# Gate and up by another form of seven products, with products copied within PSUM, and a new order of loads in the first merge

### Which function is being tuned?

```python
h = rms_norm(x, norm_mix[l])
proj = h @ w_in[l]          # split into b_a, c_a, u_a, u_p, q_x, g_a, g_p, g_x
# y_a (short conv), y_p (pooling), y_x (attention into the memory)
merged = sigmoid(g_a) * y_a + sigmoid(g_p) * y_p + sigmoid(g_x) * y_x
x = x + merged @ w_out[l]
h = rms_norm(x, norm_ffn[l])
x = x + (silu(h @ w_gate[l]) * (h @ w_up[l])) @ w_down[l]   # D_MODEL 1024, D_FF 2816
return rms_norm(x, norm_final)
```

### Which lines change?

Gate and up take Winograd's form of the seven products. It needs four sums of weight blocks and four of token blocks, and products P1, P6 and P7 are accumulated in one PSUM bank. P1 is needed by itself as well: ScalarE copies it from its bank to another one, and TensorE adds P6 there (a first matmul without `start`). ScalarE takes a copy of P5 and one of P1+P6 out to SBUF; VectorE makes the two halves of "up" (`up 1`, `up 2`) with one addition each, and ScalarE's silu reads gate straight from two PSUM banks in one operation. P4, the last product of a chunk, is issued in the next chunk, behind its P1 and P5. The six banks 0 to 5 serve two chunks by turns; the output projection tiles between take banks 6 and 7 and sit inside a chunk, behind P5. "Down" of a half opens on the first eight chunks before the last P4. In the first merge the two loads of later rows are issued behind the completed transposition of the two rows before them, where they stood ahead of it. Some loads of residual rows for "down" wait for less, since other scratch tiles are used. The core of the diff:

```diff
 # TensorE
-            prod("M4", bC, ws(512), xh(1, 1), True)
-            room(("guD", hf, c), 1, bD)
-            prod("M5", bD, ws(1536), sums("11+12"), True)
-            room(("guA", hf, c), 1, bA)
-            prod("M1", bA, we(1024), sums("11+22"), True)
-            pe.wait_ge(*at("M4+M5", hf, c))
-            prod("M3", bD, ws(1024), xh(0, 0), False)
-            pe.wait_ge(*at("M4 kept", hf, c))
-            prod("M2", bC, ws(0), sums("21+22"), False, ("used", s))
-            pe.wait_ge(*at("M1-M4-M5", hf, c))
-            prod("M7", bA, we(512), xh(0, 1), True)
-            pe.wait_ge(*at("M3+M5 kept", hf, c))
-            prod("M6", bD, we(0), xh(1, 0), False)
+            product("P1", hf, c, bA, ws(0), x_plain(0, 0), True)
+            room(("guY", hf, c), 1, bY)
+            product("P5", hf, c, bY, we(0), sums("S1"), True)
+            if c >= 1:
+                last_product(hf, c - 1)      # waits for "up 2" of c - 1, then P4
+            between()
+
+            banks.put(("guC", hf, c), bC, 1)
+            pe.wait_ge(*at("P1 copied", hf, c))
+            product("P6", hf, c, bC, ws(1024), sums("S2"), False)
+            product("P2", hf, c, bA, ws(512), x_plain(0, 1), False)
+            pe.wait_ge(*at("P5 kept", hf, c))
+            product("P3", hf, c, bY, ws(1536), x_plain(1, 0), False, ("used", s))
+            pe.wait_ge(*at("P1+P6 kept", hf, c))
+            product("P7", hf, c, bC, we(512), sums("S3"), False)
...
             if i == 0:
                 pe.wait_ge(*at("w_down"))
+                pe.wait_ge(*at("act", hf, 7))
+                group(b, range(8)).then_inc(*done("down_ps", ("down opened", hf)))
+                last_product(hf, NF - 1)
                 pe.wait_ge(*at("act", hf, NF - 3))
-                group(b, range(NF - 2)).then_inc(*done("down_ps", ("down begun", hf)))
+                group(b, range(8, NF - 2)).then_inc(*done("down_ps", ("down begun", hf)))
 # ScalarE
-            fn(T2[:, R], bank(banks.base[("guC", hf, c)]), AF.Silu, scale=-1.0).then_inc(
-                *done("ffn_act", ("silu 1", hf, c), ("emptied", ("guC", hf, c))))
-            fn(T2[:, L], T3[:, L], AF.Silu).then_inc(*done("ffn_act", ("silu", hf, c)))
+            fn(out[:, 0:TM], of(("guA", hf, c)), AF.Silu).then_inc(
+                *done("ffn_act", ("silu", hf, c), ("emptied", ("guA", hf, c)), ("emptied", ("guC", hf, c))))
...
+            fn(bank(banks.base[("guC", hf, c)]), bank(banks.base[("guA", hf, c)]), AF.Copy).then_inc(
+                *done("ffn_act", ("P1 copied", hf, c)))
+            act.wait_ge(*at("P5", hf, c))
...
+            fn(kept[:, L], bank(banks.base[("guY", hf, c)]), AF.Copy).then_inc(*done("ffn_act", ("P5 kept", hf, c)))
+            if c >= 1:
                 silu(hf, c - 1)
+            act.wait_ge(*at("P6", hf, c))
...
+            fn(kept[:, R], bank(banks.base[("guC", hf, c)]), AF.Copy).then_inc(*done("ffn_act", ("P1+P6 kept", hf, c)))
 # VectorE: sums of weight blocks, products, order within a chunk
-            tt(wx[c % 2][:, 0:1024], w[:, 0, :], w[:, 1, :], ALU.add).then_inc(*done("sum_dve", ("w sums a", hf, c)))
-            tt(wx[c % 2][:, 1024:1536], rg(s, 0, 512), rg(s, 1536, 2048), ALU.add)
-            tt(rg(s, 512, 1536).rearrange("p (a b) -> p a b", a=2), quads[:, 0:4:2, :], quads[:, 1:4:2, :],
-               ALU.subtract).then_inc(*done("sum_dve", ("w sums", hf, c)))
+            tt(wx[c % 2][:, 0:1024].rearrange("p (a b) -> p a b", a=2), quads[:, 2:4, :], quads[:, 0:4:2, :],
+               ALU.subtract).then_inc(*done("sum_dve", ("w T1 T3", hf, c)))
+            tt(rg(s, 1024, 1536), rg(s, 1536, 2048), wx[c % 2][:, 0:512], ALU.subtract).then_inc(
+                *done("sum_dve", ("w T2", hf, c)))
+            tt(wx[c % 2][:, 1024:1536], rg(s, 512, 1024), rg(s, 1024, 1536), ALU.subtract).then_inc(
+                *done("sum_dve", ("w sums", hf, c)))
...
-            tt(T[q4][:, R], bank(b + 2), T[q4][:, L], ALU.add).then_inc(*done("ffn_dve", ("M4+M5", hf, c)))
-            tt(T[q5][:, L], bank(b), T[q4][:, R], ALU.subtract).then_inc(*done("ffn_dve", ("M1-M4-M5", hf, c)))
-            tt(T[q3][:, 0:1024].rearrange("p (a b) -> p a b", a=2), bank(b, 2).rearrange("p (a b) -> p a b", a=2),
-               T[q5][:, L].unsqueeze(1).broadcast_to((P, 2, 512)), ALU.add).then_inc(
-                *done("ffn_dve", ("M1-M4-M5+M7", hf, c), ("emptied", ("guA", hf, c))))
-            tt(T[q1][:, R], bank(b + 2), T[q3][:, R], ALU.add).then_inc(
-                *done("ffn_dve", ("M6 added", hf, c), ("emptied", ("guD", hf, c))))
+            tt(T[up][:, L], bank(banks.base[("guY", hf, c)]), T[kept][:, R], ALU.add).then_inc(
+                *done("ffn_dve", ("up 1", hf, c), ("emptied", ("guY", hf, c))))
+            tt(T[up][:, R], bank(banks.base[("guC", hf, c)]), T[kept][:, L], ALU.add).then_inc(
+                *done("ffn_dve", ("up 2", hf, c)))
...
+                up_2(hf, c - 1)
             if c + 1 < NF:
                 w_sum_a(hf, c + 1)
...
+                w_sum_b(hf, c + 1)
             if c >= 1:
                 activated(hf, c - 1)
             elif hf == 1:
                 last_norm(0, NT - 1)
...
+            up_1(hf, c)
 # the DMA queue of SyncE, first merge
             if j in (2, 3, 5, 6):
-                for n in range(2):
-                    i = {2: 0, 3: 2, 5: 4, 6: 6}[j] + n
-                    if i + 4 < NT:
-                        load_b(i + 4)
+                first = {2: 0, 3: 2, 5: 4, 6: 6}[j]
+                for i in (first, first + 1):
                     sp.wait_ge(*at("b normed", i))
                     if i >= 1:
                         sp.wait_ge(*at("h", 1, i - 1))
                     transpose(("h", 1, i), HB[:, :, i * P:(i + 1) * P])
+                if first < 4:
+                    sp.wait_ge(*at("h", 1, first + 1))
+                    for i in (first + 4, first + 5):
+                        load_b(i)
```

More of the change, by code:

```diff
@@ L38 @@
 WD = (4, 5, 6, 8, 9, 10, 12, 13, 14, 16, 17)
-XS = ("11+22", "21+22", "11+12")
+XS = ("S1", "S2", "S3")
 class Steps:
@@ L181 @@
 PLACE, BEFORE = ring_places()
-ROLES = ((0, 1, 2, 3, 4, 5, 6), (0, 3, 4, 5, 6, 1, 2))
+ROLES = ((0, 1, 5, 4, 6), (0, 5, 1, 4, 6))
 def emit(nc, known):
@@ L339, in roles @@
         r = ROLES[hf]
-        return r[:3] + r[3 + 2 * (c % 2):5 + 2 * (c % 2)]
+        return (r[0],) + r[1 + 2 * (c % 2):3 + 2 * (c % 2)]
     L, R = slice(0, 512), slice(512, 1024)
@@ L481, in o_tile @@
         def o_tile(hf, i):
-            b = room(("o", hf, i), 2)
+            b = room(("o", hf, i), 2, 6 if hf else None)
             for q in range(4):
@@ L489, in o_tile, with product, x_plain, last_product @@
                 *done("o_ps", ("o", hf, i), *([("used", ("wo", hf, q)) for q in range(4)] if i == NT - 1 else [])))
[L491 to L500, removed]
+        def product(name, hf, c, bk, w, x, first, *used):
+            ins = None
+            for k in range(4):
+                ins = engine.matmul(bank(bk), w(k), x(k), start=first and k == 0, stop=k == 3, skip_group_check=True)
+            ins.then_inc(*done("gu_ps", (name, hf, c), *used))
+        def x_plain(tk, kh):
+            return lambda k: HA[:, kh * 4 + k, TOK0 + tk * 512:TOK0 + (tk + 1) * 512]
+        def last_product(hf, c):
+            pe.wait_ge(*at("up 2", hf, c))
+            product("P4", hf, c, banks.base[("guC", hf, c)], lambda k: wx[c % 2][:, 1024 + k * P:1024 + (k + 1) * P],
+                    x_plain(1, 1), False)
+        def gate_up(hf, c, between):
+            s, e_, b = ("gu", hf, c), wx[c % 2], 3 * (c % 2)
+            bA, bC, bY = b, b + 1, b + 2
             def ws(o):
@@ L509, in sums @@
                 return lambda k: ring[:, PLACE[("xs", n)], k * 512:(k + 1) * 512]
-            def xh(tk, kh):
-                return lambda k: HA[:, kh * 4 + k, TOK0 + tk * 512:TOK0 + (tk + 1) * 512]
-            room(("guC", hf, c), 1, bC)
+            room(("guA", hf, c), 1, bA)
             pe.wait_ge(*at("w sums", hf, c))
             pe.wait_ge(*at("x sums", hf, 3))
-            prod("M4", bC, ws(512), xh(1, 1), True)
-            room(("guD", hf, c), 1, bD)
-            prod("M5", bD, ws(1536), sums("11+12"), True)
-            room(("guA", hf, c), 1, bA)
-            prod("M1", bA, we(1024), sums("11+22"), True)
-            pe.wait_ge(*at("M4+M5", hf, c))
-            prod("M3", bD, ws(1024), xh(0, 0), False)
-            pe.wait_ge(*at("M4 kept", hf, c))
-            prod("M2", bC, ws(0), sums("21+22"), False, ("used", s))
-            pe.wait_ge(*at("M1-M4-M5", hf, c))
-            prod("M7", bA, we(512), xh(0, 1), True)
-            pe.wait_ge(*at("M3+M5 kept", hf, c))
-            prod("M6", bD, we(0), xh(1, 0), False)
+            product("P1", hf, c, bA, ws(0), x_plain(0, 0), True)
[12 more added lines that the diff above has]
+            product("P7", hf, c, bC, we(512), sums("S3"), False)
         def down(hf, i):
@@ L632, in tensor @@
             for c in range(NF):
```

(140 more changed lines are left out.)

### What did one profiled run look like?

One profiled execution on the slowest core, in us unless ns is written; L12 is line 12 of the kernel. 1 busy time (PEld: TensorE's weight loads), 2 busy tenths in 40 slices (PEclk: granted clock), 3 DMA queues, 4 the chain that ended last, 5 costly groups with the idle time before them and its releaser, 6 DMA issues.

```text
span 1130.7 us, 15160 instructions; the slowest of 8 cores (1117.6 to 1130.7 us)
## 1 busy us (share of the span) xinstructions
PE 1093.1 (97%) x5398; PEld 522.4 (46%) x5398; DVE 694.1 (61%) x830; ACT 345.5 (31%) x616; POOL 79.1 (7%) x153
## 2 busy tenths in 40 slices
PE   7999999997999999999999999999999999999998
PEld 3666555453544444444444444444444434444444
DVE  5544464562765655654357586698856478998323
ACT  5434334323212223331221132133334133333211
POOL 2100100100011010001001010210000000000000
PEclk9999999998999999999999999999999999999999
DMA  9999892688488989365025268499859435410232
GB/s 247 172 198 164 122 212 66 94 144 136 75 140 212 254 172 173 66 138 112 1 56 112 38 113 222 133 167 173 162 142 268 130 75 85 84 19 1 84 109 106
DMA packets 78921, 146.38 MB, mean 129 GB/s; under 512 B 46571, under 2 KB 46571, under 8 KB 78592
## 3 DMA queue, kind: packets, MB, share of 16 engines
q0 software_dynamic: 21456, 77.64, 40.7%
q1 hardware_dynamic: 57392, 67.78, 22.4%
HBM read 185.27 MB, written 23.07 MB: 184 GB/s over the span
## 4 chain that ended last, share of the span: by engine, by line
PE 86%; DVE 6%; DMA 4%; issue 3%; ACT 1%; DVEq 0%; SPq 0%; ACTq 0%
PE ps L357 65%; PE ps L499 20%; DVE tmp L944 4%; DMA arena<-hb 3%; DMA arena<-x 1%; DVE tmp L1015 1%; ACT tmp L645 1%; PE ps L370 0%; DVEq L78 0%; ACT tmp L703 0%; DVE hb L947 0%; DVE smx L1045 0%; ACT hA L645 0%; DVE arena L944 0%; DVE tmp L1139 0%
## 5 line engine op out<-in xcount | busy, mean ns | idle before, releaser
L944 DVE TENSOR_TENSOR tmp<-ps,tmp 128x512 f32<-128x512 f32 (+3 forms) x242 | 223.6, 924 | 212.8 <-PE ps L357 179.4
L357 PE MATMUL ps<-arena,ring 128*128 128x512 bf16 (+1 forms) x1600 | 333.3, 368 | 7.8 <-ACT tmp L645 7.8
L645 ACT ACTIVATE tmp<-ps 128x512 f32<-128x512 f32 (+4 forms) x224 | 165.5, 758 | 475.0 <-PE ps L357 243.5
L357 PEld LDWEIGHTS ps<-arena,ring 128*128 128x128 bf16 x1600 | 157.0, 98 | 179.7 <-issue 11.9
L357 PE MATMUL ps<-hA,ring 128*128 128x512 bf16 (+4 forms) x1088 | 202.5, 344 | 3.0 <-ACT hA L645 2.5
L357 PE MATMUL ps<-arena 128*128 128x512 bf16 (+1 forms) x854 | 181.3, 374 | 0.0
L357 PEld LDWEIGHTS ps<-hA,ring 128*128 128x128 bf16 x1088 | 106.0, 98 | 93.4 <-issue 5.9
L357 PEld LDWEIGHTS ps<-arena 128*128 128x128 bf16 x854 | 83.6, 98 | 96.3
L499 PE MATMUL ps<-hA,ring 128*128 128x512 bf16 x352 | 90.5, 379 | 13.2 <-DVE tmp L944 10.9
L944 DVE TENSOR_TENSOR tmp<-tmp 128x1024 f32<-128x1024 f32 (+7 forms) x64 | 70.2, 1097 | 41.1 <-ACT tmp L645 36.1
L499 PE MATMUL ps<-ring 128*128 128x512 bf16 x352 | 90.9, 381 | 0.0
(11 more groups left out here) (88 smaller groups left out, 683.8 us busy)
## 6 DMA issues: line engine op xcount, KB each, us to landing
ring<-w_in POOLq DMA_DIRECT2D x48, 512.0 KB, 12.8
ring<-w_gate_up POOLq DMA_DIRECT2D x44, 512.0 KB, 6.1
arena<-x SPq DMA_DIRECT2D x32, 512.0 KB, 6.6
tmp<-x_scr SPq DMA_DIRECT2D x24, 512.0 KB, 4.6
x_scr<-arena SPq DMA_DIRECT2D x16, 512.0 KB, 4.3
out<-tmp SPq DMA_DIRECT2D x15, 512.0 KB, 3.0
arena<-w_down POOLq DMA_DIRECT2D x11, 512.0 KB, 28.7
ring<-w_kv POOLq DMA_DIRECT2D x8, 512.0 KB, 17.4
```

The source lines that it names most:

```text
L357: ins = engine.matmul(o, l, r, start=s0, stop=s1)
L645: return engine.activation(out=out, in_=in_, func=func, **kw)
L944: return engine.tensor_tensor(out=out, in0=in0, in1=in1, op=op)
```

### What were the times without the change?

| | |
|---|---|
| time, median of 3 runs | 1134.28 us (1133.84 to 1161.94) |
| profiled execution: its time, and its span | 1132.28 us, 1130.7 us |
| spans of the 8 cores | 1117.6 to 1130.7 us |
| TensorE matmuls busy | 1093.1 us, 97% of the span |
| VectorE busy | 694.1 us, 61% |
| ScalarE busy | 345.5 us, 31% |
| TensorE's share of the chain that ended last | 86%, of it 20% of the span in gate and up (L499) |
| VectorE's share of that chain | 6% |

### What did the forecast say?

The prediction took TensorE to bound the kernel, with its gaps as what can be won. From 1134 us it took 16 us for gate and up and 10 us for the first merge: 1108 us, range 1098 to 1119 us.

### Did it help?

Faster: a run takes 2.6% less time than it did.

The kernel after takes 0.9742 of the time before (95% interval 0.9714 to 0.9771): 1105.1 us where the kernel before took 1134 us, so about 29 us less. (Executions in which the cores of one die ran at a lower granted clock are left out of the ratio.) The profiled execution took 1105.11 us.

What follows compares the result with a forecast made beforehand.

Steps and rivals of the forecast that it cites:

- 16 us in gate and up: Gate and up: closing TensorE's gaps takes 17 us off, with a microsecond given back at the halves' edges, so 16.
- 10 us in the first merge: First merge: loads out of the transpositions' way win most of a half to all of 13 us, 10 us, from slow cores.
- 0.35 us a chunk: Gate and up: chunks start 6.42 us apart but need 6.1 us; about 0.35 us each, 15 us over 44 chunks.
- the wait of 2.23 us at the start of half 1: Start of half 1: TensorE's wait for weight sums, which the new order no longer puts behind the last norm.
- the microsecond that was forecast: Edges of the halves: a microsecond given back from the 17 us taken off.
- VectorE, which filled the old chunk: Gate and up: VectorE loses two PSUM readings and some weight sums, so TensorE should run without a gap.
- one product or more: Gate and up: the new waits all stand at least this far behind what they need, so TensorE runs without a gap.
- the difference between the cores, 13.1 us: First merge: core 3 ends 13.1 us before core 5, read as core 5's stall and the slow clock behind it.
- The way to the other side: First merge: last two loads arrive after 276.78 us, lengthening the stall by 10 us or more on every core; with gaps, 1144 us.
- its other half: Gate and up: the chain of ScalarE copies and P4's wait leave gaps as large as the old; part of the 1144 us case.

### Why was the prediction right?

**The time.** It forecast 1108 us, from 16 us in gate and up and 10 us in the first merge; measured were 1105 us, 17 us and 12 us. With the new products and the old order of loads the kernel took 0.9851 of the time before, and with the loads' new order as well 0.9742.

**Main cause, the first part: TensorE's gap in each chunk of gate and up, about 17 us.** The chunks stood 6.42 us apart and stand 6.04 us apart now, which is what their 28 matmuls take; 44 times 0.38 is 17 us. The prediction had 0.35 us a chunk, the distance of the starts less 28 times a matmul's share in "down", and so read the size from the right rows. Also right: the wait of 2.23 us at the start of half 1 is gone. The edges cost more than the microsecond that was forecast: the waits of the first chunks are now 1.66 and 0.50 us in half 0 and 0.70 and 0.44 us in half 1, 3.3 us together. The loads of residual rows, which now wait for less and which no run put back alone, have no visible part. From the first product of each half on, the gaps make 8.4 us a half, and the chunks that took longer than the rest (1.6 and 2.5 us over before, 0.8 and 1.6 us over after) bring that to about 9.2 and 9.3 us; the halves became 9.1 and 9.5 us shorter.

**The step that failed** is the reason given for that gap: "VectorE, which filled the old chunk, loses two of its PSUM readings and some of the weight sums, so TensorE should run without a gap". VectorE did not fill it. In nearly every old chunk it sat idle 0.53 us, until the product M5 was there, and TensorE then waited for VectorE to read that product out. With 0.55 us of VectorE's work a chunk taken out of the kernel before, the chunk stayed at 6.42 us. With VectorE's work kept and only two products exchanged on TensorE, so that two products instead of one stood between M5 and the one that adds to its bank (M3), the chunk fell to 6.24 us and the core without the stall of the first merge ended 8.6 us earlier. The gap was a chain: a product, its read-out from PSUM, the next product into that bank, 2.11 us from the first product's start to the last one's, with 1.72 us of matmuls inside. The prediction's other reason, that the new waits all stand "one product or more" behind what they need, is too weak as it was put, since M3 stood one product behind M5 as well. In the new form two stand between: P6 adds to a bank that ScalarE fills while P5 and P4 run. Where there is no P4 yet, in the first chunk of a half, P6 starts 1.05 and 0.98 us behind P5 and not 0.86 us (core 5). That the sum came out all the same is in part luck: the gap has one size whatever makes it, and the reason given did not tell that the new form would close it. The exchange of two products in the old kernel won only half, since ScalarE's copy of M3+M5 and VectorE's last weight sums then ended last; how much of the other half the new form owes to VectorE's smaller load and how much to its order was not taken apart.

**Main cause, the second part: the stall of the first merge, about 12 us.** TensorE waited there for ScalarE, and ScalarE for a transposition that frees a buffer. The prediction took the difference between the cores, 13.1 us, for this stall and the slow clock behind it, and most of it was. In the windows of the kernel before, core 5 (us, busy times by engine, then the granted clock, DMA share, GB/s):

```profile
265.00:281.00 16.00, 8.45 (x42) 3.79 (x41) 0.64 (x2) 4.02 (x7) 0.00 (x0) 0.83 0.78 115
...
280.50:284.00 3.50, 3.42 (x9) 1.22 (x10) 3.25 (x3) 3.44 (x4) 0.00 (x0) 0.50 0.00 0
...
287.00:290.00 3.00, 2.36 (x22) 1.85 (x19) 2.90 (x3) 1.57 (x2) 0.00 (x0) 1.00 0.00 0
```

From 265 to 273 us, until TensorE ran dry, the granted clock was 1.00; from 280.5 to 284 us, behind the wait, it was 0.50, the lower of the two levels, and from 287 us on 1.00 again. TensorE reached gate and up at 657.43 us on this core and at 645.36 us on a core without the stall, 12.1 us later. Of these 0.8 us were there before the stall (262.40 beside 261.59 us at the same matmuls); the wait itself is 7.55 us, and most of the rest is the slower clock and a wait of 0.85 us behind it. The prediction expected the transpositions to land sooner and the last two loads to come later; both happened. What it did not see is how sharply this switches: what counts is whether one transposition, that of row 3, is issued ahead of a burst of five weight loads that GpSimd issues. The loads of rows 6 and 7, issued side by side with the transposition of row 2, held that one up (it was issued at 245.3 us, its successor only at 259.1 us) and so pushed row 3's behind the burst, which starts at 256.3 us. Behind the burst it took 17.6 us to land; ahead of it, in the kernel after, the slower of the two took 5.1 us. With only the loads of rows 6 and 7 moved the stall was on no core (1107.3 us), with only those of rows 4 and 5 moved it was on five of eight (1116.7 us).

**The way to the other side,** the last loads arriving too late behind the transpositions, had no part: they start at 252.8 us and the last of their squares starts at 262.96 us without a wait. Nor had its other half, gaps left by ScalarE's copies and by the wait ahead of P4: past the first two chunks of a half the chunks have none.

### What carries over to other kernels?

When TensorE waits for another engine, look whether that engine was busy or itself idle just before: idle, and waiting for the first engine's own product, means a chain. Here the remedy was another product in between; less work for VectorE changed nothing. The Trainium skill, on its page Perfetto Trace Analysis, section Matmuls, says that independent groups of matmuls should go round the PSUM banks so that one bank's read-out overlaps the next group's matmuls. This case's trace agrees: with one product's matmuls to cover a read-out TensorE lost 0.39 us a chunk, and with two that gap was gone, though 0.20 us came up at two other waits.

When cores that do the same work end in two groups, compare the order of issue of one DMA against another's on a core of each group; in this kernel the transfer that frees a buffer belonged ahead of the burst of larger ones, even though other loads started later for it.

### What did the runs show of the hardware?

In the first merge a transposition by DMA of 256 KB landed in 3.1 to 6.6 us with one weight load of 512 KB beside it (rows 2 and 3 on the eight cores of the kernel after), in 6.7 to 13.7 us with two more loads beside it (row 2 on those of the kernel before), and in 16.7 to 18.8 us when GpSimd had issued a burst of loads just before, although SyncE issued it (row 3 on the four cores with the stall). The Trainium skill's page DMA: Bandwidth & Descriptors, section "Issuing engines are not separate DMA queues", says that transfers started by different engines run on the same 16 DMA engines and interleave; the trace agrees, with these durations.

ScalarE's copy of 128x512 f32 from one PSUM bank to another took 0.58 us, that from PSUM to SBUF 0.60 us, so keeping a product in PSUM for TensorE to add to cost no more than taking it out.
